# The order of VectorE's work between the branch product and the out projection, and two scaled sums handed to GpSimd

### What does this kernel compute?

```python
    o = _rmsnorm(o, gla_norm_g).reshape(B, T, GLA_VDIM) * jax.nn.silu(gate_a)
    y_a = o @ w_proj_a
    ...
    four = jnp.einsum('btgc,gcd->btgd', four, w_four).reshape(B, T, FOURIER_DIM) * jax.nn.silu(gate_b)
    y_b = four @ w_proj_b

    merged = jax.nn.sigmoid(mg_a) * y_a + jax.nn.sigmoid(mg_b) * y_b
    x = x + gate[:, None] * (merged @ w_out)
    return x, s_f, s_b
...
    y_sample = _rmsnorm(hs, final_norm_g)
```

### What was edited?

The low parts of the first block's operands and weights, which stood together behind the last group's `merge` (or ahead of the last step's third one), are spread between the four merges of the last step and between the first three quarters, in the order in which the products read them. The load of the seventh weight part, `load_ow(6)`, moves in SyncE's list from behind the store of the last pass's 7th merged group to behind that of its 15th. In the last block, two of VectorE's three scaled sums (a product with the gate, then a sum with `x_end`) are done by GpSimd, and VectorE's list of that block is reordered; the counts in `END` follow.

```diff
--- before.py
+++ after.py
@@ -687,8 +687,8 @@
         FINAL = NM - 1
         ME_ORDER = (0, 2, 1, 3, 4, 5, 6)
         AD = 5 * FINAL
-        END = {"u2": AD + 1, "u4": AD + 2, "t22": AD + 4, "22": AD + 6, "t12": AD + 8, "t21": AD + 10, "11": AD + 12,
-               "12": AD + 14, "21": AD + 16}
+        END = {"u2": AD + 1, "u4": AD + 2, "t22": AD + 4, "22": AD + 6, "11": AD + 8,
+               "12": AD + 10, "21": AD + 12}
         ME_MADE = ("s1", "s2", "s3", 0, 2, 1, "s4", 3, 4, 5, 6)
 
         def me_made(b, what):
@@ -1071,7 +1071,7 @@
                     if at == 2:
                         load_ow(2)
                         load_ow(3)
-                    elif at == 6:
+                    elif at == 14:
                         load_ow(6)
                     elif at == 3:
                         sp.wait_ge(s_s, summed_a(p, 3))
@@ -1309,6 +1309,14 @@
                         pool.wait_ge(s_copied, 2 * b + 2)
                     pool.wait_ge(s_ad, 5 * b + 4 + u)
                     finish_rows(b, u, slice(0, D), 2 * (2 * b + u) + 1).then_inc(s_add, 1)
+            pool.wait_ge(s_ad, END["u2"])
+            for u, sl in enumerate((slice(512, D), slice(0, 512))):
+                y = yt[FINAL % 2][u][:, sl]
+                pool.wait_ge(s_yst[u], 16 * (FINAL - 1))
+                pool.tensor_tensor(y, u2o[:, :], res_gate[:, 1, sl], ALU.mult).then_inc(s_add, 1)
+                pool.wait_ge(s_add, 4 * FINAL + 2 * u + 1)
+                pool.wait_ge(s_xin[u], 16 * NM)
+                pool.tensor_tensor(y, y, x_end[u][:, sl], ALU.add).then_inc(s_add, 1)
 
         @block.scalar
         def _(act):
@@ -2372,8 +2380,9 @@
                 p, i = divmod(step, NPROD)
                 if step:
                     merge(step - 1, 3)
-                if step + 1 < NPROD * NA:
-                    low_op(step + 1)
+                if step + 1 == NPROD * NA:
+                    break
+                low_op(step + 1)
                 merge(step, 0)
                 merge(step, 1)
                 if step and i == 0:
@@ -2393,19 +2402,19 @@
                         low_ow(1)
                     elif i == 5:
                         low_ow(2)
-                    elif i == 6:
-                        for j in (2, 1):
-                            low_me(0, j)
-                        sum_me(0, 3)
-                        low_ow(3)
                 merge(step, 2)
+
+            for j in (2, 1):
+                low_me(0, j)
+            sum_me(0, 3)
+            low_ow(3)
+            merge(NPROD * NA - 1, 0)
+            low_me(0, 3)
+            merge(NPROD * NA - 1, 1)
+            low_ow(4)
+            merge(NPROD * NA - 1, 2)
+            low_me(0, 4)
             merge(NPROD * NA - 1, 3)
-            low_me(0, 3)
-            low_ow(4)
-            for j in (4, 5):
-                low_me(0, j)
-            low_ow(5)
-            low_me(0, 6)
 
             def add_quarter(b, step):
 
@@ -2439,10 +2448,13 @@
                 if b:
                     scale_rows(b - 1, 0)
                 else:
-                    low_ow(6)
+                    low_me(0, 5)
+                    low_ow(5)
                 add_quarter(b, 1)
                 if b == 0:
                     add_quarter(b, 2)
+                    low_me(0, 6)
+                    low_ow(6)
                 for n in range(3):
                     sum_me(b + 1, n)
                 if b:
@@ -2491,11 +2503,11 @@
             dve.wait_ge(s_yst[1], 16 * (FINAL - 1))
             scaled_sum(y[1][:, sl[1]], u4o[:, :], 1, 1, END["u4"])
             end_quarter(1, 1, 3, 3, y[1][:, sl[1]], END["t22"])
-            scaled_sum(y[0][:, sl[1]], u2o[:, :], 0, 1, END["22"])
-            scaled_sum(y[1][:, sl[0]], u2o[:, :], 1, 0, END["t12"])
+            end_quarter(0, 0, 0, 4, x_end[0][:, sl[0]], END["22"])
             scale_rows(FINAL - 1, 1)
-            end_quarter(0, 0, 0, 4, x_end[0][:, sl[0]], END["t21"])
+            dve.wait_ge(s_add, 4 * FINAL + 2)
             end_quarter(0, 1, 2, 5, y[0][:, sl[1]], END["11"])
+            dve.wait_ge(s_add, 4 * FINAL + 4)
             end_quarter(1, 0, 3, 6, y[1][:, sl[0]], END["12"])
             scale_rows(FINAL, 0)
             dve.wait_ge(s_rt3, 6 * FINAL + 8)
```

### Where does the old version spend its time?

The page is one execution under the profiler, slowest core; times in us unless marked ns, Lnnn a source line. Parts: engine busy times, 40 slices in busy tenths (PEclk is TensorE's granted clock), DMA queues, the critical chain, the costliest instruction groups (busy, mean ns, idle before and its releaser), DMA issues.

```text
span 1931.1 us, 30194 instructions
## 1 busy us (share of the span) xinstructions
PE 1871.2 (97%) x10393; PEld 1750.0 (91%) x10393; DVE 1208.0 (63%) x2112; ACT 941.4 (49%) x1961; POOL 640.7 (33%) x671
## 2 busy tenths in 40 slices
PE   7899999999999999999999998999999999998997
PEld 2899999999999999999999996888898899996886
DVE  4978877785444435644444454666656567578787
ACT  4565667653445446444455324777742142243343
POOL 0136634034334512334333000000842024342644
PEclk9999999999999999999999999999999999999998
DMA  7578878967898989779788968655456766785443
GB/s 287 210 270 276 294 277 318 378 242 268 275 327 293 313 314 356 233 236 294 256 280 274 348 206 337 247 218 194 184 208 213 229 204 222 245 286 181 163 164 131
DMA packets 174817, 494.78 MB, mean 256 GB/s; under 512 B 15120, under 2 KB 72906, under 8 KB 164300
## 3 DMA queue, kind: packets, MB, share of 16 engines
q1 hardware_dynamic: 160844, 442.53, 66.5%
q10 hardware_dynamic: 13824, 50.34, 6.5%
HBM read 323.98 MB, written 159.39 MB: 250 GB/s over the span
## 4 chain that ended last, share of the span: by engine, by line
PE 72%; DVE 9%; DMA 7%; POOL 4%; issue 4%; ACT 3%; SPq 1%; ACTq 0%; DVEq 0%; POOLq 0%
PE bank L2576 46%; PE bank L2922 5%; PE bank L2876 5%; DMA x_st<-in_x 3%; PE bank L2740 3%; PE bank L2707 3%; PE bank L2805 2%; PE bank L2718 2%; PE bank L2729 1%; PE bank L2520 1%; POOL h_lo L1165 1%; POOL yt L1303 1%; DVE me_op L2215 1%; POOL yt L1300 1%; DVE me_s L2348 1%
## 5 line engine op out<-in xcount | busy, mean ns | idle before, releaser
L2576 PE MATMUL bank<-h_hi,w_op 128*128 128x384 f32 x4032 | 1051.4, 336 | 15.0 <-ACT outs L1382 4.7
L2576 PEld LDWEIGHTS bank<-h_hi,w_op 128*128 128x128 f32 x4032 | 731.8, 188 | 21.0 <-issue 21.0
L2576 PE MATMUL bank<-h_lo,w_op 128*128 128x384 f32 x2016 | 675.0, 335 | 0.0
L2576 PEld LDWEIGHTS bank<-h_lo,w_op 128*128 128x128 f32 x2016 | 379.5, 188 | 0.0
L1870 DVE TENSOR_TENSOR w_op<-w_raw,w_op 128x512 fp32r<-128x512 f32 x240 | 189.3, 789 | 90.1 <-ACT w_op L1342 87.3
L1190 POOL TENSOR_TENSOR decs<-decs,qk_s 128x192 f32<-128x192 f32 x192 | 128.3, 706 | 326.8 <-ACT decs L1416 326.5
L1342 ACT ACTIVATE w_op<-w_raw 128x512 fp32r<-128x512 f32 x240 | 149.2, 623 | 158.4 <-PE bank L2576 155.8
L2955 PE MATMUL bank<-ow_op,me_op 128*128 128x512 f32 x756 | 177.3, 395 | 7.6 <-DVE u4o L2427 3.8
L2955 PEld LDWEIGHTS bank<-ow_op,me_op 128*128 128x128 f32 x756 | 143.5, 191 | 41.2 <-issue 5.7
L2922 PE MATMUL bank<-op_a,a_op 128*128 128x384 f32 x1008 | 174.9, 334 | 0.0
L2922 PEld LDWEIGHTS bank<-op_a,a_op 128*128 128x128 f32 x1008 | 174.6, 188 | 0.1
(11 more groups left out here) (274 smaller groups left out, 2844.8 us busy)
## 6 DMA issues: line engine op xcount, KB each, us to landing
w_op<-wt_dram SPq DMA_DIRECT2D x192, 512.0 KB, 5.8
wt_dram<-w_op ACTq DMA_DIRECT2D x96, 512.0 KB, 4.7
w_raw<-in_w_in SPq DMA_DIRECT2D x48, 768.0 KB, 6.4
w_raw<-in_w_in SPq DMA_DIRECT2D x24, 1024.0 KB, 6.9
qk_dec<-decs SPq DMA_DIRECT2D x48, 384.0 KB, 6.6
mg_dram<-outs SPq DMA_DIRECT2D x24, 768.0 KB, 7.6
swap<-qk_s SPq DMA_DIRECT2D x48, 192.0 KB, 5.9
v_dram<-outs SPq DMA_DIRECT2D x24, 384.0 KB, 4.9
```

The lines of the kernel that those rows point to most:

```text
L2576: ins = pe.matmul(bnk, w_op[slot][:, part, k, :], h[:, j, k, :], start=(first and k == 0 and part == 0 and h is h_hi), stop=(k == HK - 1 a ...
```

### How fast was the old version?

| what | value |
|---|---|
| median of 3 runs | 1928.45 us (1926.27 to 1932.3) |
| profiled execution, own time | 1932.9 us |
| its span in the profile | 1931.1 us |
| TensorE busy | 1871.2 us (97%) |
| VectorE busy | 1208.0 us (63%) |
| ScalarE busy | 941.4 us (49%) |
| GpSimd busy | 640.7 us (33%) |

### What happened to the run time?

Run time stayed within half a per cent, up by 0.37%.

The changed kernel takes 1936.22 us as the median of 6 runs (1933.84 to 1938.45) against 1928.86 of the kernel before: a ratio of 1.0037 (95% interval 1.0024 to 1.005), so by that interval 4.6 to 9.6 us slower. The profiled execution spans 1935.1 us, 4.0 more than the one before. That pair of spans understates the loss.

What follows compares the result with a forecast made beforehand. Around the change of stage no engine is full; a chain of small waits sets when the out projection runs unbroken. Terms 6 + 1.5 - 1.5 = +6 us gave 1934.5 us, range 1929.5 to 1941.

Steps and rivals of the forecast that it cites:

- The late copy: At the change of stage, ScalarE's copy of the first out product ends near 1754, not 1745.7.
- Next block 6 us late: In the out projection, the next me block's load leaves near 1760 instead of 1752.83; its products start near 1768, +6 us.
- The fall of the clock: TensorE idles some 8 us ahead of the fifth product; its clock falling adds up to 3 us, 1.5 counted.
- The end: In the last block, four operations of 0.69 us leave VectorE, 2.8 us; a gain of 1.5 us counted.
- The new order alone would win a few us: At the change of stage, VectorE's new order removes the wait ahead of the second product; alone it wins a few us.

### Why was the prediction right, and where a term was off?

**The main cause.** The change makes the kernel 7.4 us slower by its medians (4.6 to 9.6), because the load of the next me block (the left operand of the next 256 tokens) leaves 5.9 us later, 24.51 us behind the first product of the out projection instead of 18.60, and the whole rest of the projection follows that load: in five traces the last block's sums came 158.6 to 159.0 us behind it. It leaves late through two edits that do harm only together. The load of the seventh weight part left at 1744.08 instead of 1724.23, and ScalarE, whose list was not changed, rounds that weight ahead of copying the first product. VectorE's new list has the me block's last split behind three quarters, and the first of them waits for that copy. With the load alone put back the kernel took 1929.0 us (0.999 of before). With the late load alone in the old kernel it took 1927.96 (0.9991). With both kept but the copy put ahead of that weight in ScalarE's list it took 1928.34 (0.9993). Each of the three takes the loss away: their intervals end at 1.0003 or below, and that of the change begins at 1.0024.

**The late copy: right.** The forecast put the end of the copy near 1754, from the sum that releases the load, 5.5 us of flight, the rounding and the copy. It ended at 1751.25 + 0.58 = 1751.83, in an execution that was 1.43 us ahead at the first product, so at 1753.3 on the time scale of the kernel before.

**Next block 6 us late: the mechanism right, the number partly luck.** The forecast was that the late copy holds back VectorE's list and with it the next block's load, so that the next block's products start 6 us late, near 1768 instead of 1762.2. It put the load 7.2 us late; it left 5.9 late. The products it had wrong: on that same scale the first one came at 1765.57 + 1.43 = 1767.0, and in the kernel before it was not at 1762.2 but at 1763.7, so it came only 3.3 us late. The 1762.2 was counted with the mean of eight products, and the first two of them were slower: TensorE's clock had fallen, as the windows of its timeline show (window, its length, PE busy and matmuls, granted clock, DMA share, GB/s), and the chain that ended last went through 24 matmuls in 7.33 us:

```profile
1756.30:1758.00 1.70, 1.65 (x6) 0.80 1.12 379
1758.00:1760.00 2.00, 2.00 (x6) 0.50 0.99 367
1760.00:1762.00 2.00, 2.00 (x9) 0.81 1.03 412
```

```profile
1756.35 7.33 PE bank L2955 x24
```

So the next block started at 1756.35 + 7.33 = 1763.7 there. But it is VectorE's list behind the load, and not this product, that sets the time of what follows. VectorE's fourth quarter, in the kernel before and in the changed one, shows it:

```profile
1766.23 0.68 DVE L2427 TENSOR_TENSOR yt<-bank,u2o 128x512 f32<-128x512 f32 x1
```

```profile
1770.84 0.68 DVE L2436 TENSOR_TENSOR yt<-bank,u2o 128x512 f32<-128x512 f32 x1
```

It starts 32.00 us behind the first product before and 38.04 after, and the last block's sums 177.27 and 183.27: 6.0 us late both times, as the load was (5.9). Behind that load the quarter starts 13.4 us before and 13.5 after.

**The fall of the clock: mis-sized.** The forecast counted 1.5 us for it, half of an estimate of up to 3 us for which it gave no row. The clock did fall in the changed kernel:

```profile
1751.90:1754.00 2.10, 2.02 (x5) 0.50 0.00 0
1754.00:1756.00 2.00, 2.00 (x7) 0.50 0.00 0
1756.00:1758.00 2.00, 2.00 (x9) 0.84 0.00 0
1758.00:1760.00 2.00, 2.00 (x11) 1.00 0.60 173
```

The rows are windows of the changed kernel's timeline, with the same columns. The three products behind the gap took 10.62 us for 36 matmuls, where the 48 ahead of it took 11.08, which is 8.31 for 36: TensorE lost 2.3 us. But it was done at 1762.60 and then waited 2.98 us for VectorE's split, so the loss was not on the path: the term measured 0.

**The end: mis-sized.** The forecast counted 1.5 us of gain for the four operations of 0.69 us that leave VectorE. The end gained 0.57 us. VectorE gave most of the 2.8 us back, since other operations took longer beside GpSimd's new ones: the second sum took 1.66 us instead of 0.69, the scaling by the row norm 2.30 instead of 1.28, and two more sums 0.85 and 0.87 instead of 0.69, which is 2.3 us. VectorE's products that read a PSUM bank kept their 0.69 us beside the same GpSimd operations. The Trainium skill, page "SBUF — State Buffer", section "Who interferes with whom", says that a VectorE instruction with two SBUF inputs contends with a GpSimd instruction that reads SBUF, and one with at most one SBUF input, outside the two-port modes, does not. The trace agrees: beside GpSimd it is 0.69 us for the form that reads a bank and 0.85 to 2.10 for sums and products of the same size with two SBUF inputs, which took 0.69 where GpSimd was idle. The gain itself is the same in the other traces: from the sum into `u4o` to the end it is 19.06 us with the load put back and 19.02 with the copy put ahead of the late weight, and 19.54 in the old kernel with the late load, whose end is the old one.

**"The new order alone would win a few us": wrong.** With the load put back the order ran without the late copy, and the kernel took 1929.0 us, no less than before clear of noise (0.9977 to 1.0003). The me load still left 0.6 us later than in the kernel before (19.16 us behind the first product against 18.60), because the last split now stands behind three quarters in VectorE's list, and the last block's sums came 0.5 us later (177.80 against 177.27). The new end gives that back: to the end of the span it was 196.86 us against 196.87. The gaps of TensorE that the order closes were not on the path.

**The sum.** 6 + 1.5 - 1.5 = 6 was forecast. The traces show 6.0 + 0 - 0.6 = 5.4 behind the first product. Two terms were too large by 1.5 and 0.9 with opposite signs and nearly cancel, and the 6 was counted on TensorE's products, which came 3.3 late: that the sum is so close is partly luck. The medians give 7.4 with an interval that holds both; what the median has beyond 5.4 lies within the spread of the code ahead of that product, which no run here separates from a real difference.

### What carries over to other kernels?

When a load is moved later, look at what stands behind its first reader in that reader's own list: an engine that works in order makes everything behind it late as well. Find the one transfer that starts the next stage, here the next block's operand, and judge a new order by when that transfer can leave; gaps of the busiest engine ahead of it may cost nothing. Two edits that are each free can cost together, so try each alone before blaming either.

### What did the runs show of the hardware that was not expected?

TensorE's granted clock went to its lower level (0.50, the 1.2 GHz one) after some short gaps inside a stage that is otherwise full. In the kernel before, the gap of 2.62 us behind the first product was followed by means of 0.62 and 0.58 from 1739.7 to 1744, and that of 3.78 us by 0.50 between 1758 and 1760. With the late load alone in the old kernel, 0.50 from 1749 to 1752 followed a gap of 4.20 us. Each time it was back at 1.00 later: from 1744, from 1762 and from 1756 on. The length of a gap alone does not tell: a gap of 2.59 us with the load put back, and one of 2.46 with the copy put ahead of the late weight, were followed by 1.00 throughout, and later ones of 2.81 and 2.73 us in the same two kernels by 0.50.

The 1 MB weight load also held back the small loads of gates and of the other branch that share its queue. In the kernel before, one of these took 7.8 us to land, and VectorE waited 3.7 us in all for them, most of it at once:

```profile
1734.09 0.56 DVE L2332 TENSOR_TENSOR mg_a<-u4a,mg_a 128x384 f32<-128x384 f32 x1 [2.89 <-DMA mb_a<-meb_dram]
```

With the weight load moved behind them they took at most 4.5 us and that wait was gone, in the changed kernel and in the old one with the late load alike; with the load put back a wait of 2.59 us for them was there again. In the old kernel with the late load, where the me load does not hang on the copy, the trace is 2.5 us shorter from the first product to the end. Its runs do not show that gain clear of noise (0.9981 to 1.0002).
